# One tile's front ahead of the others, and the second expert table gathered per token

## What was changed

Tile 0 goes alone through input projection, gMLP, attention, output projection, queries and key scores (the last for all 8 heads at once, kept in SBUF). Then the input projection and the attention of the other four tiles run; between their VectorE instructions stand the 8 routings of tile 0 and its 128 dot products with gathered rows of the first table. After that come the output projections of the other tiles and the expert sums.

The second table is gathered per token: one gather brings the 128 rows (8 heads x 16) of one token, slot on the partition. For this the row numbers and the weights of a tile are transposed on TensorE, and the weights of a token stand as one column of a 128 x 32 matrix that is zero elsewhere (four such buffers, one for each group of 32 tokens). The matmul of a token writes 32 rows of the sum; four successive tokens belong to four different groups of 32. GELU, gates and weights are made once per tile instead of once per step, and the first table of a tile is done before the second table of that tile begins.

w_in, w_out and w_q are loaded twice (tile 0, the rest); the cached keys and values have one buffer each instead of two. The rings hold 6 and 6 buffers.

```diff
-UR, VR = 8, 4
+UR, VR = 6, 6
+RING = 3
+ROUTE_PROJ = {6: 2, 13: 3, 20: 4}
+ROUTE_ATT = {3: 5, 9: 6, 15: 7}
+ROUTE_STEP = {g: [g + 2] for g in range(HEADS, 3 * HEADS)} | {g: [2 * g - 22, 2 * g - 21] for g in range(24, 31)}
+V_LEAD = 32
+EID_AT = 92
...
+        DOTS_PROJ = 3 * TOPK
...
+        def dots_by_unit(u):
+            return DOTS_PROJ * (u - NC + 1) // N_REST_U
+
+        def dots_by_group(i):
+            return DOTS_PROJ + (SLOTS - DOTS_PROJ) * (i - NG0 + 1) // N_ITER
...
@@ TensorE
-                for c in range(2):
-                    mm = pe.matmul(acc[0:n, c, :], diag[s][:, 0:n], v_ring[s][:, c * 512:(c + 1) * 512],
-                                   start=False, stop=False, skip_group_check=True)
+            def weigh(t, j):
+                i = (V_END[t - 1] if t else 0) + j
+                s, c, g = i % VR, j // GROUPS, j % GROUPS
+                m = CG if t < SAMP else NSAMP // GROUPS
+                pe.wait_ge(v_landed[s], 16 * (i // VR + 1))
+                for e in range(2):
+                    mm = pe.matmul(acc[CG * g:CG * g + m, e, :], wd[g][:, c * CG:c * CG + m],
+                                   v_ring[s][:, e * 512:(e + 1) * 512], start=False, stop=False, skip_group_check=True)
                 mm.then_inc(v_free, 1)
...
+            turn_h(0)
+            for u in range(NC + 2):
+                if u < NC:
+                    project(u)
...
+            attend(0, NG0)
...
+            project_out(0, 0)
+            project_out(0, 1)
+            turn_h(1)
...
+            for h in range(HEADS + 1):
+                if h < HEADS:
+                    queries(0, h)
+                if h >= 1:
+                    key_scores(0, h - 1)
...
+            for u in range(NC, len(UNITS) + 2):
+                if u < len(UNITS):
+                    project(u)
...
+            attend(NG0, NG)
+            pe.wait_ge(w_out_again, 16)
+            pe.wait_ge(att_ready, len(ATT))
+            turn_eid(0)
+            for t in range(1, NT + 1):
+                if t < NT:
+                    project_out(t, 0)
+                    project_out(t, 1)
...
+                if t >= 2:
+                    turn_xn(t - 1)
...
+            queries(1, 0)
+            turn_weights(0)
+            start_sum(0)
+            for h in range(HEADS):
+                if h < HEADS - 1:
+                    queries(1, h + 1)
+                key_scores(1, h)
+                for j in range(TOPK):
+                    weigh(0, TOPK * h + j)
+            for t in range(1, NT):
...
+                    turn_weights(t)
+                start_sum(t)
+                for j in range(V_OF[t]):
+                    weigh(t, j)
+                    if 1 <= t < SAMP - 1 and j == EID_AT:
+                        turn_eid(t + 1)
...
@@ VectorE
+            route(0)
+            route(1)
+            for u in range(NC, len(UNITS)):
...
+                if UNITS[u] in qk_at:
+                    rotate(qk_at[UNITS[u]], u)
...
+                if u - NC in ROUTE_PROJ:
+                    route(ROUTE_PROJ[u - NC])
+                dots_to(dots_by_unit(u))
...
+            def experts_between(i, j):
+                if j == 0 and i - NG0 in ROUTE_ATT:
+                    route(ROUTE_ATT[i - NG0])
+                lo, hi = dots_by_group(i - 1), dots_by_group(i)
+                dots_to(lo + (hi - lo + 1) // 2 if j == 0 else hi)
+
+            attend(NG0, NG, experts_between)
...
+            copy_eidT(0)
+            finish_gates(0)
+            for t in range(1, NT + 1):
+                if t < NT:
+                    add_x(t)
+                if t == 1:
+                    weights(0)
+                if t >= 2:
+                    norm_x2(t - 1)
+            dve.wait_ge(xn_ready, 2)
+            set_x(1)
+            route(HEADS)
+            route(HEADS + 1)
+            for t in range(1, NT):
+                for h in range(STEPS[t]):
+                    g = FIRST[t] + h
+                    ks = ROUTE_STEP.get(g, [])
+                    for i, k in enumerate(ks):
+                        dots_to(g * TOPK + (i + 1) * TOPK // (len(ks) + 1))
...
+                        route(k)
...
+                    dots_to((g + 1) * TOPK)
...
+                if t < SAMP:
+                    set_x(t + 1)
+                weights(t)
+                if t == 1:
+                    copy_eidT(1)
...
@@ GpSimd
-            for i in range(TOPK):
-                gather_u(i)
-            for i in range(NSTEP * TOPK):
-                if i + TOPK < NSTEP * TOPK:
-                    gather_u(i + TOPK)
-                gather_v(i)
+            for i in range(U_END[0]):
+                gather_u(i)
+            for j in range(V_LEAD):
+                gather_v(0, j)
+            for j in range(V_OF[0] - V_LEAD):
+                gather_u(U_END[0] + j)
+                gather_v(0, V_LEAD + j)
+            for j in range(V_OF[0] - V_LEAD, U_OF[1]):
+                gather_u(U_END[0] + j)
+            for t in range(1, NT):
+                for j in range(V_OF[t]):
+                    if t + 1 < NT:
+                        if t + 1 < SAMP:
+                            gather_u(U_END[t] + j)
+                        elif j % 2 == 0 and j // 2 < U_OF[SAMP]:
+                            gather_u(U_END[t] + j // 2)
+                    gather_v(t, j)
```

More of the change, by code:

```diff
@@ new lines, in build @@
+        kc = cut(area_w, 0, PAIRS, CK)
+        vc = cut(area_w, PAIRS * CK, CK // P, DB)
+        w_o = cut(area_w, 0, KD, D)
+        wq_ring = [cut(area_w, 2 * PIECE + s * WQ, KD, 2 * P) for s in range(2)]
+        s_rest = cut(area_w, 0, NT - 1, HEADS, 2 * NKEYS)
+        x_first = cut(area_w, RING * PIECE, D)
+        s_first = cut(area_w, RING * PIECE + D, HEADS, 2 * NKEYS)
+        cand = cut(area_w, RING * PIECE + 3 * D, TOPK * TOPK)
+        cand_left = cut(area_w, RING * PIECE + 3 * D + 256, TOPK * TOPK)
@@ new lines, in build, with out_half, units_through @@
+        k_at = {u: i for i, u in enumerate(KS)}
+        NQ0 = 4
+        MIX_AT = {0: 4} | {t: NC + 14 + 2 * (t - 1) for t in range(1, NT)}
+        STATS_AT = {0: 0} | {t: NC + t - 1 for t in range(1, NT)}
+        APPLY_AT = {t: STATS_AT[t] + (2 if t == 0 else 5) for t in range(NT)}
+        def out_half(u):
+            return half(u % 3) if u < NC else half((u - NC) % 2)
+        def units_through(m):
+            return m + 1 if m < NC else NC + (NT - 1) * (m - NC + 1)
+        ATT, GROUP = [], []
@@ L251, in build @@
+        for pr in range(PAIRS):
+            GROUP.append([len(ATT), len(ATT) + 1])
+            ATT += [(2 * pr, 0), (2 * pr + 1, 0)]
+        NG0, NU0 = len(GROUP), len(ATT)
+        n_pairs = PAIRS * (NT - 2)
+        for i in range(n_pairs):
+            pr, t = i // (NT - 2), 1 + i % (NT - 2)
             GROUP.append([len(ATT), len(ATT) + 1])
             ATT += [(2 * pr, t), (2 * pr + 1, t)]
-            if i % 3 == 2:
+            for b in range(i * NB // n_pairs, (i + 1) * NB // n_pairs):
@@ L275, in scored_in @@
[L275 to L301, removed]
+        samp_group = {b: GROUP.index([samp_at[b]]) for b in range(NB)}
+        def grouped(t):
             return t == SAMP
@@ new lines, in _ @@
+            load_x(0)
+            sp.dma_start(gain[:], gains[0:1, :].broadcast_to([P, D])).then_inc(gain_in, 16)
+            sp.dma_start(ident[:], ident_c).then_inc(ident_in, 16)
+            for m in range(RING):
+                load_w(m)
+            for t in range(1, NT):
+                load_x(t)
+            for m in range(RING, NC):
+                sp.wait_ge(proj_done, units_through(m - RING))
+                load_w(m)
+            sp.wait_ge(proj_done, units_through(4))
+            load_w_o(0)
@@ L341, in _ @@
+            sp.wait_ge(proj_done, units_through(5))
+            load_w_o(1)
+            sp.wait_ge(proj_done, units_through(6))
+            for h in range(2):
+                load_wq(wq_first[h], h, wq_in[h])
+            sp.dma_start(keys, keysT).then_inc(keys_in, 16)
             sp.wait_ge(h_ready, NT)
             sp.dma_start(gain[:], gains[1:2, :].broadcast_to([P, D])).then_inc(gain_in, 16)
[L344 to L350, removed]
@@ new lines, in _ @@
+            for i in range(2):
+                store_k(i)
+            for m in range(NC, 2 * NC):
+                if m < NC + RING:
+                    sp.wait_ge(q_done[1], 4 + 2 * (m - NC))
+                else:
+                    sp.wait_ge(proj_done, units_through(m - RING))
+                load_w(m)
+            for i in range(2, 2 * NT):
+                store_k(i)
+            sp.wait_ge(proj_done, len(UNITS))
+            for h in range(2):
+                load_wq(wq_ring[h], h, wq_again[h])
@@ L673, in score_head @@
-            def score_head(k):
-                pe.wait_ge(wq_in[k], 16)
-                queries(0, k, k)
-                turn_queries(0, k)
-                if k == 0:
-                    pe.wait_ge(keys_in, 16)
-                key_scores(0, k, k)
```

(236 more changed lines are left out.)

1079 lines of the change are left out of this document (482 added, 597 removed).

## What the kernel has to compute

```python
h = rmsnorm(x, attn_norm)
u, vn, q, k, v = mix_projection(h, w_in)          # 1024 x 2816
x += concat([u * (w_s_tril @ vn + b_s),           # gMLP chunk, 256 columns
             dilated_window_attention(q, k, v)]) @ w_out   # 12 heads of 64; samples also use a cache
# expert layer
xt = rmsnorm(x, ffn_norm)
q = (xt @ w_q).reshape(T, 8, 2, 128)
s = einsum('thcd,hcnd->thcn', q, sub_keys)        # 128 scores for each of two halves
s1, i1 = top_k(s[:, :, 0], 16); s2, i2 = top_k(s[:, :, 1], 16)
top_s, pos = top_k(s1[..., :, None] + s2[..., None, :], 16)   # of 256 sums
eid = take(i1 * 128 + i2, pos); g = softmax(top_s)
hid = gelu(einsum('thkd,td->thk', u_tab[eid], xt))
x += einsum('thk,thkd->td', g * hid, v_tab[eid])
y = rmsnorm(x, final_norm)
```

## The kernel as it stood

| | |
|---|---|
| median of 3 runs | 1894.81 us (1892.46 to 1898.94) |
| profiled execution, its own time | 1890.51 us |
| its span | 1888.1 us |
| TensorE (PE) busy | 1585.0 us (84%) |
| VectorE (DVE) busy | 1152.7 us (61%) |
| ScalarE (ACT) busy | 400.6 us (21%) |
| GpSimd (POOL) busy | 1056.5 us (56%) |
| moved by DMA | 640.99 MB, of it 634.44 MB read from HBM |
| granted TensorE clock, mean | 0.99 |

### Its profile

How to read it: one execution, slowest core, us unless ns; L and a number is a source line. 1 busy time by engine, 2 the same in 40 slices (tenths; PEclk the granted TensorE clock), 3 DMA queues, 4 the chain that set the end, 5 groups by cost and what they waited for, 6 DMA issues and landing times.

```text
span 1888.1 us, 19348 instructions
## 1 busy us (share of the span) xinstructions
PE 1585.0 (84%) x5414; PEld 730.2 (39%) x5414; DVE 1152.7 (61%) x3207; ACT 400.6 (21%) x1051; POOL 1056.5 (56%) x1168
## 2 busy tenths in 40 slices
PE   6999888898888888888888878888887888887777
PEld 3566455445444443333333333333333333332211
DVE  1320266376878878666666666667666666666641
ACT  2111344212222112111111211111112111111212
POOL 4000000034666666667777776677777677777773
PEclk9999899999999999999999999999999999999999
DMA  7210675759999999999999999999999999999996
GB/s 232 68 63 18 221 276 209 248 192 337 355 375 389 387 383 392 393 380 408 408 408 407 407 405 375 395 392 410 409 408 401 376 407 398 403 393 409 410 400 236
DMA packets 188136, 640.99 MB, mean 339 GB/s; under 512 B 19408, under 2 KB 35072, under 8 KB 187936
## 3 DMA queue, kind: packets, MB, share of 16 engines
q0 software_dynamic: 160640, 587.53, 80.0%
q1 hardware_dynamic: 27424, 52.60, 8.1%
HBM read 634.44 MB, written 5.60 MB: 339 GB/s over the span
## 4 chain that ended last, share of the span: by engine, by line
PE 29%; DMA 23%; DVE 20%; POOL 15%; issue 10%; ACT 1%; DVEq 0%; SPq 0%; ACTq 0%; POOLq 0%
POOL area_r L1339 15%; DMA area_r<-in_v_tab,eid 11%; DMA area_r<-in_u_tab,eid 10%; PE bank L651 9%; DVE area_r L1223 9%; PE bank L474 8%; PE bank L622 4%; PE bank L593 1%; PE bank L564 1%; PE bank L412 1%; PE bank L517 1%; DMA area_w<-in_w_in 1%; DVE area_v L1156 1%; DVE area_v L1152 1%; DVE area_c L1160 1%
## 5 line engine op out<-in xcount | busy, mean ns | idle before, releaser
L651 PE MATMUL bank<-area_r,area_c 128*128 128x512 f32 (+1 forms) x2176 | 1036.3, 606 | 236.1 <-DMA area_r<-in_v_tab,eid 227.5
L1223 DVE CUSTOM_DVE_ANT_0 area_r<-area_r,bank 128x1024 f32<-128x1024 f32 x544 | 644.1, 1219 | 323.4 <-DMA area_r<-in_u_tab,eid 316.7
L651 PEld LDWEIGHTS bank<-area_r,area_c 128*128 128x128 f32 (+1 forms) x2176 | 369.4, 184 | 833.6 <-issue 527.8
L1339 POOL DMA_INDIRECT area_r<-in_v_tab,eid x544 | 512.1, 941 | 282.9 <-PE bank L651 163.4
L1339 POOL DMA_INDIRECT area_r<-in_u_tab,eid x544 | 511.8, 941 | 246.3 <-issue 136.4
L877 ACT ACTIVATE area_c<-ident,wts 128x128 f32<-128x128 f32 (+1 forms) x544 | 202.8, 393 | 573.9 <-PE bank L651 562.3
L474 PE MATMUL bank<-area_w,area_t 128*128 128x384 f32 (+1 forms) x448 | 158.8, 510 | 8.0 <-DMA area_w<-in_w_in 6.5
L622 PE MATMUL bank<-area_w,area_t 128*128 128x256 f32 (+3 forms) x640 | 145.0, 380 | 2.0 <-ACT area_c L718 1.3
L622 PEld LDWEIGHTS bank<-area_w,area_t 128*128 128x128 f32 (+1 forms) x640 | 110.4, 174 | 45.4 <-issue 21.0
L474 PEld LDWEIGHTS bank<-area_w,area_t 128*128 128x128 f32 x448 | 84.5, 193 | 70.6 <-issue 17.5
L1317 POOL MEMSET area_x<- 128x192 f32 x2 | 0.5, 258 | 152.3 <-ACT area_r L718 152.3
(11 more groups left out here) (136 smaller groups left out, 1012.2 us busy)
## 6 DMA issues: line engine op xcount, KB each, us to landing
area_w<-in_k_cache SPq DMA_DIRECT2D x8, 1920.0 KB, 9.1
area_w<-in_v_cache POOLq DMA_DIRECT2D x8, 1920.0 KB, 9.1
area_w<-in_w_in SPq DMA_DIRECT2D x6, 1536.0 KB, 12.6
area_r<-in_u_tab,eid POOLq DMA_INDIRECT x544, 6.5
area_r<-in_v_tab,eid POOLq DMA_INDIRECT x544, 6.5
area_w<-in_w_q SPq DMA_DIRECT2D x8, 1024.0 KB, 14.7
area_x<-in_x_p SPq DMA_DIRECT2D x8, 512.0 KB, 8.9
area_w<-in_w_out SPq DMA_DIRECT2D x1, 4096.0 KB, 14.4
```

The costliest lines, as they stand in the source:

```text
L651: mm = pe.matmul(acc[0:n, c, :], diag[s][:, 0:n], v_ring[s][:, c * 512:(c + 1) * 512], start=False, stop=False, skip_group_check=True)
L1223: vec.tensor_tensor_reduce(out=u_ring[s], in0=u_ring[s], in1=x_cur, scale=1.0, scalar=0.0, op0=ALU.mult, op1=ALU.add, accum_out=hid[:, j:j ...
L1339: nc.gpsimd.indirect_dma_start(out=ring[s], out_offset=None, in_=table, in_offset=bass.IndirectOffsetOnAxis(ap=eid[:, column:column + 1], ...
```

## Timing with the edit

Change in run time: +5.9%.

| | before | after |
|---|---|---|
| median, both timed beside each other (8 runs each) | 1896.34 us (1892.46 to 1901.45) | 2008.67 us (2006.17 to 2015.11) |
| ratio after to before, 95% interval | | 1.0594 (1.0575 to 1.0613) |
| profiled execution, its own time | 1890.51 us | 2001.23 us |
| its span | 1888.1 us | 1999.4 us |
| first matmul of a second-table sum | 436.2 us | 616.0 us |

The change made the kernel 5.9% slower. The two rows in the middle already split the loss: the first sum comes 180 us later, and the rest, with 109 gathers less to do, is only 69 us shorter. 180 - 69 is the 111 us between the spans.

The account below looks back on a forecast made before the run. The prediction took DMA to bound the kernel from 520 us to the end. Sums beginning near 580 us, 1258 us of gathers, 15 us for weights loaded again and 60 us for late gathers, boundaries and tail gave 1913 us, range 1845 to 1965.

Parts of the forecast that it names:

- first sum at 580 us: Front: second-table sums start only after all tiles' attention and output projection, near 580 us, against about 436 before.
- 960 gathers of 1.31 us (1258 us): Stage of the sums: 960 gathers stay there, each 0.524 MB at 400 GB/s, 1258 us in all.
- 75 us for everything else: After the first sum: some 15 us for weights loaded again, 60 us for late tile 1 gathers, tile boundaries and tail.
- Tile 0 alone, about 150 us, then 145 us for the other projections: Start of the front: tile 0 alone takes 150 us, then the other tiles' projections 145 us.
- Attention 205 us, now bound by VectorE: Other tiles' attention: 205 us, bound by VectorE, which gets 167 us of dot products and 80 us of routings in the front.
- the time ahead of the sums could be won: Front: DMA share is only 0.16 to 0.66, so tile 0's 128 first-table gathers can be put there.
- 168 us leave the full stage: Stage of the sums: tile 0's 128 first-table gathers of 1.31 us move to the front, 168 us less.
- gathers cost the same however they are ordered: Gathers of both tables: 1088 of them, 1.31 us each, cost about 1427 us in any order.
- 15 us for weights loaded again: Added to the gathers after the first sum: loading 6 MB of weights again costs some 15 us.
- The matmuls on 32 columns relieve TensorE: Second-table sums: matmuls on 32 columns relieve TensorE, which isn't the limit; no size given.
- The strongest way to the other side: Front: dots and routing fit attention's gaps, sums begin near 520 us, kernel ends at 1850 us; faster was given 0.34.

## Review

### Why the prediction was wrong

**The direction was right, the size was not.** Forecast were 1913 us (1845 to 1965) against a measured 2008.67 us. The sum had three terms: first sum at 580 us, 960 gathers of 1.31 us (1258 us), 75 us for everything else. The trace has 616 us, then 954 gathers (1250 us at 1.31) and 133 us of everything else. So two terms were too small, and they make up the miss of 86 us against the traced span of 1999 us: the front by 36 us, 31 of them in the attention, and everything else by 58 us.

**Main cause of the slower kernel: the front grew by more than the moved gathers were worth.** The first second-table sum came at 616 us instead of 436 us, 180 us later, while the stage behind it got only 69 us shorter (1452 to 1383 us). By then 134 gathers had been issued instead of 25. The prediction let 128 gathers, 168 us, leave the stage; against the kernel before it is 109, worth 143 us of full DMA, so even a perfect stage behind would not have paid for the longer front. Of the 180 us, 78 lie ahead of the attention of the other tiles, 94 in it and 8 behind it. With most of the moved work left out (few rows per gather of tile 0, short dot products, two key buffers) the first sum still came at 548 us: 112 of the 180 us stay, 74 ahead of the attention, 31 in it, 7 behind it.

**Tile 0 alone, about 150 us, then 145 us for the other projections: right.** It was 141 and 147 us. This split is dear by itself: the attention of the other tiles starts at 288 us instead of 210, and with most of the moved work left out at 284. The 112 us that stay hold the eight routings, the second pass over w_in and w_out, and tile 0's own chain; no run took these apart. The traces show two parts of it. In the attention TensorE waited 12 us for the second copy of w_out, with and without the moved work. Queries and key scores kept TensorE busy for 63 us ahead of the first sum, instead of 9 us before the change, when nearly all of them stood between the sums; and TensorE was busy 142 of the 147 us of the other projections and 84 of the 92 us behind the attention.

**"Attention 205 us, now bound by VectorE": this step failed.** The premise before it, that the time ahead of the sums could be won because its DMA share was 0.16 to 0.66, mixed stages. In the attention the share was 0.72 over 142 us, 102 us of DMA time already, and 74 gathers of 1.31 us add 97: an estimate of 199 us from these rows, whatever VectorE does. That the forecast of 205 us lies near it is luck: it named VectorE as the limit and left DMA out. The runs showed both. The stretch took 236 us; with VectorE relieved of 75 us it took 228, with two key buffers (and two weight loads moved out) 219, with both 202 at a DMA share of 0.99, and with an eighth of the gathers' bytes as well 173. Several limits lay close together, so each relief alone gave about 20 us of time (1990.9 and 1987.3 against 2008.7) and only both and the bytes together gave 68 (1940.3). So DMA time alone held the attention at about 200 us, and the other 34 of the 236 went with the two reliefs. The cached values kept their one buffer in all runs; a second one wasn't tried. The loads of the cached keys show the contention: median 9.1 us to landing before, 17.7 us after; with both reliefs 24.4 us, and 14.6 us when the gathers of that kernel brought an eighth of their bytes. The Trainium skill, "DMA: Bandwidth & Descriptors", section "Issuing engines are not separate DMA queues", says that DMAs started by different engines run on the same 16 engines and interleave; this trace agrees, with keys issued by SyncE and gathers by GpSimd.

**"168 us leave the full stage", with 75 us for everything but the gathers: this step failed too.** Only 69 us left it. The prediction held that gathers cost the same however they are ordered, but everything besides them grew from 59 us (1452 us less 1063 gathers of 1.31 us) to 133 us; the rate fell from 1.37 us a gather to 1.45. With the dot products of tiles 1 to 4 cut short, the stage took 1337 us: about 47 us of the 133 are VectorE, some 25 of them from 1400 to 1700 us, where two routings stand beside 16 dot products (207 gathers, and 226 with the short ones). Two other stretches make up some 60 us of the rest by the trace: 616 to 900 us (186 gathers; 217 fit at 1.31 us) and 950 to 1050 us (56 gathers; 76 fit, and the short dot products brought 61). No run was made of them alone. In the first, TensorE does the queries of four tiles in blocks of 11.4 us between 16 sums, frees no buffer meanwhile, and GpSimd waited for it 12 times, 28.2 us in all, from 700 to 900 us. The second is the seam between tile 0 and tile 1, where first-table gathers run with no second-table gathers beside them.

**"15 us for weights loaded again": wrong.** Without those 6.3 MB the kernel took 2008.85 us. They were issued from 601 to 778 us, in the stretch where GpSimd waited for TensorE, and without them no more gathers were issued there (137 from 700 to 900 us in both kernels).

**"The matmuls on 32 columns relieve TensorE": only when rows wait.** TensorE's timeline of the changed kernel, once with tokens waiting and once with tokens arriving one by one:

```profile
780.05 0.64 PE L703 MATMUL bank<-area_r,area_c 128*32 128x512 f32 x3
780.09 0.62 PE L703 MATMUL bank<-area_r,area_v 128*32 128x512 f32 x1
...
781.77 1.91 PE L703 MATMUL bank<-area_r,area_c 128*32 128x512 f32 x8
...
799.15 1.90 PE L703 MATMUL bank<-area_r,area_c 128*32 128x512 f32 x4 [0.63 <-DMA area_r<-in_v_tab,eidT]
801.71 1.90 PE L703 MATMUL bank<-area_r,area_v 128*32 128x512 f32 x4 [0.65 <-DMA area_r<-in_v_tab,eidT]
```

In the first lines four matmul records start within 0.04 us and last 0.6 us each. Each is of another token, since their weights come from four buffers (three in area_c, one in area_v): four tokens run side by side. In the chain of work that ended last, 16 such records, four tokens, took 1.91 us; before the change 16 records, four slots, took 6.88 us there. In the last lines one token alone takes 1.90 us, and before the change a slot alone took 1.96 us: no gain. The Trainium skill, "TensorE: Matmul & The Clock Gate", section "Part 3: Packing small matmuls — row/col tiling", gives 2.38 times for three matmuls of 32 columns side by side; the run here shows four side by side, while their rows lie ready. Mostly they don't: gathers of the two tables alternate at 1.31 us each at best, so a token's rows come every 2.6 us (799.15 and 801.71 above). In all, the sums kept TensorE busy for 979 us instead of 1036.

**The strongest way to the other side** was that the dot products and routings fit into the gaps of the attention and the sums begin near 520 us. Even the run without most of that work began them at 548 us.

### What to carry to other kernels

Before moving transfers into an earlier stage, add up the busy time of DMA stage by stage, not over the whole front: a stage with a share of 0.72 has room for 40 us in 142, not for 97. When two engines, a buffer and DMA are all near their limit in one stretch, taking one of them away tells little; take two away together and see which share then goes to 1. A pipeline that pairs two streams gather by gather loses its slack when one of them must be complete, tile by tile, before the other starts.

### What the runs showed of the hardware

The mean granted TensorE clock was lower in the attention where TensorE waited more. It was 0.90 before (busy 121 of 142 us) and 0.72 after (busy 139 of 236 us), between waits of up to 12 us; with few rows per gather it was 0.84 (114 of 173 us). In the seam of the changed kernel TensorE ran no matmul from 960 to 1010 us, and the granted clock was 0.50 (1.2 of 2.4 GHz); from 1030 to 1050 us, busy for 14 us, it was 1.00.

TensorE's busy time in the attention rose although it had fewer matmul records (121 us with 1145, 139 us with 1085): the score matmuls of the samples took 788 ns instead of 623 ns each. With two key buffers, when TensorE no longer waited for keys ahead of them (18.8 us in the changed kernel), they took 613 ns. How much of the attention's length the lower clock makes up in all wasn't tried.
